# RMS sums moved into the output projections, one vector operation per convolution tap, and a reordered RWKV pair loop in a four-layer encoder

### What is the reference?

```python
def rmsnorm(x, g):
    y = x * lax.rsqrt(jnp.mean(x * x, axis=-1, keepdims=True) + RMS_EPS)
    return y * g
for i in range(4):                        # kinds: RWKV-7, Hyena, Conformer, RWKV-7
    shift, scale, gate = split(silu(c) @ mod_w[i] + mod_b[i])
    h = rmsnorm(x, norm_g[i]) * (1 + scale) + shift
    x = x + gate * (mixer(h) * silu(h @ w_gate)) @ w_out
y = rmsnorm(x, final_g)
...
# Conformer mixer
u = a * jax.nn.sigmoid(b)
u = depthwise_conv(u, dw_w, dw_b)         # 31 taps, each channel on its own
u = jax.nn.silu(layernorm(u, ln_g, ln_b))
```

### What does the change do?

Three parts, and some smaller ones that belong to them.

1. **Norm.** ACT squares each new `BX` half right after DVE has written it, and PE sums it between the output products with the squares as the stationary operand and one column of `MEAN` as the moving one (`squares`, 6 calls a tile). The sums are then token-major: 128 tokens on the partitions, 3 columns a half. Root and reciprocal act on 3 columns; DVE spreads the result into a diagonal block, and one product a half with `MEAN` brings it back to all partitions (`r_full`). Multiply, scale and shift go by halves. `out_act` no longer waits for its stores, prefetches `XO` two tiles ahead into `XOUT` (memory of its own), and loads the root's table first. In the start, PE waits for `xn_ready` before `mod_rounds`.
2. **Conformer.** One operation a tap over both streams with the padding between them (798 columns), into two accumulators by turns; two last operations add them. The gate part of `BY` moves behind tap 12.
3. **Pairs.** `L` moves right behind `ab` of the group before, is split by direction (banks `SC[1]` and `SC[0]`), writes `L1B` first and makes `LNB` on DVE; ACT's cast goes; `LN` moves behind `packR`. `packA` goes ahead of `u4`, `rate1` and `y3`. `v0`..`v7` and `V` shift. Between pairs the head norm's sums go earlier among `r4`..`r7`, and the last three operations (`gated`) come behind `L`.

```diff
-GROUP_ORDER = (... "x4", "sa3", "rate0", "v7", "u4", "modS", "p3", "rate1", "y3", "V", "packA", "modR", "ab")
+GROUP_ORDER = ("rhs0", "z1", "v0", "sa0", "packR", "x0", "v1", "p0", "modA", "KS", "u0", "v2", "rhs1", "y0", "mask0", "x1", "v3", "sa1", "mask1",
+               "u1", "v4", "modB", "p1", "BS", "lora", "x2", "v5", "rhs2", "y1", "mask2", "u2", "v6", "sa2", "decay0", "decay1", "modC", "bt", "x3",
+               "v7", "p2", "decay2", "u3", "rhs3", "y2", "decay3", "exp", "x4", "V", "sa3", "rate0", "packA", "u4", "modS", "p3", "rate1", "y3",
+               "modR", "ab", "L")
-              "y3", "ks", "r4", "r5", "ksb", "r6", "r7", "mean", "rate0", "rate1", "var", "varb", "packA", "norm", "ab")
+              "y3", "ks", "mean", "r4", "ksb", "msq", "r5", "rate0", "packA", "var", "rate1", "r6", "ab", "L", "spread", "r7", "varb", "norm", "gated")
...
+            def squares(n, k):
+                for h in range(2):
+                    pe.wait_ge(sq_ready, n * 2 * KT + 2 * k + h + 1)
+                    for c in range(3):
+                        t = h * HALF + c * P
+                        mm = pe.matmul(SC[h][:, c:c + 1], SQ[:, k % 2, t:t + P], MEAN[:, 0:1], start=(k == 0 and c == 0), stop=(k == KT - 1 and c == 2))
+                    mm.then_inc(sq_used, 1)
             def norm(l):
-                for k in range(KT):
-                    pe.wait_ge(sq_ready, n * KT + k + 1)
-                    for h in range(2):
-                        mm = pe.matmul(pj(h), MEAN, SQ[:, k % 2, tok(h)], start=(k == 0), stop=(k == KT - 1))
+                if n == 0:
+                    for k in range(KT):
+                        squares(0, k)
+                for h in range(2):
+                    pe.wait_ge(dg_ready, n * 2 + h + 1)
+                    pe.matmul((SQB, YB)[h][:, 0:HALF], MEAN, SQ[:, 0, tok(h)], start=True, stop=True).then_inc(r_full, 1)
...
                 if l == layers[0]:
+                    pe.wait_ge(xn_ready, 2 * KT)
                     mod_rounds("mod", 0, MOD_FIRST)
...
                         done(product(i * 4 + (base + s), ...), s)
+                        if i * 4 + s:
+                            squares(NRM[l] + 1, i * 4 + s - 1)
+                squares(NRM[l] + 1, KT - 1)
...
             act.wait_ge(y_ready, (n + 1) * KT)
+            xo = XOUT[l % 3]
+            act.activation(RN[:, 0, 0:1], EPSV[:, 0:1], ACT.Sqrt)
+            for j in range(-2, KT):
+                if j >= 0:
+                    for h in range(2):
+                        act.wait_ge(pj_free[h], j + (base + 2))
+                        act.activation(SQ[:, j % 2, tok(h)], BX[:, j, tok(h)], ACT.Square).then_inc(sq_ready, 1)
+                    act.dma_start(a["xs"][n][j * P:(j + 1) * P, :], BX[:, j, :]).then_inc(x_out, 16)
+                if j + 2 < KT:
+                    act.dma_start(xo[:, j % 2, 0:T], src[(j + 2) * P:(j + 3) * P, :]).then_inc(xo_in[j % 2], 16)
-            act.wait_ge(x_out, 16 * KT * (n + 1))
...
-                C.link(v.reciprocal(RS[:, :], RS[:, :]))
+                    C.link(v.reciprocal(RN[:, h, :], RN[:, h, :]))
+                    C.link(v.scalar_tensor_tensor(RX[:, h, :, :], bc(RN[:, h, :], 2, 2), float(D), bc(HSUM[:, 0:P:HEAD], 3), ALU.mult, ALU.mult))
+                    v.tensor_tensor(SQ[:, 0, tok(h)]..., bc(RX[:, h, :, :]..., HEAD, 2), bc(ID2[:, 0, :], 6), ALU.mult).then_inc(dg_ready, 1)
...
             if step == "L":
-                v.wait_ge(abm_full, q + 1)
-                C.link(v.tensor_tensor(DN, ab, bc(MAB[:, :, :], GC, 2), ALU.mult))
-                v.tensor_tensor(m4(LN[:, :, :, :]), m4(DN), eye, ALU.add).then_inc(ln_ready, 1)
-                v.scalar_tensor_tensor(m4(L1B[:, :, :, :]), m4(DN), -1.0, eye, ALU.mult, ALU.add).then_inc(l_ready, 1)
+                for d in range(2):
+                    v.wait_ge(abm_full, q * 2 + d + 1)
+                    C.link(v.tensor_tensor(DN[:, d, :, :], SC[1 - d][:, 0:GT]..., bc(MAB[:, d, :], GC), ALU.mult))
+                    v.scalar_tensor_tensor(L1B[:, d, :, :], DN[:, d, :, :], -1.0, eye, ALU.mult, ALU.add).then_inc(l_ready, 1)
+                for d in range(2):
+                    v.tensor_tensor(LNB[:, d, :, :], DN[:, d, :, :], eye, ALU.add).then_inc(lb_ready, 1)
...
                 for tap in range(CONV):
-                    for st, (t0, ln) in enumerate(STREAMS):
-                        src = CU[:, starts[st] - PADW + tap:starts[st] - PADW + tap + ln]
-                        dst = CACC[:, 0, t0:t0 + ln]
+                    if tap == GATE_TAP:
+                        ...
+                    b = tap % 2
+                    src, dst, w = CU[:, tap:tap + T + 2 * PADW], CACC[:, b, :], CV[:, tap:tap + 1]
+                    if tap < 2:
+                        ins = v.tensor_scalar(dst, src, w, None, ALU.mult)
+                    else:
+                        C.wait(last[b])
+                        ins = v.scalar_tensor_tensor(dst, src, w, dst, ALU.mult, ALU.add)
```

More of the change, by code:

```diff
@@ L55 @@
 NV_CF = CONV + 3
+GATE_TAP = 12
 NV_HY = 14
@@ L106, in __exit__ @@
         c.n = 0
-PER = {"act": {"gate": 0}, "dve": {"mod": 0, "gates": 0, "gate": 0, "pair": 73, "hy": 188, "cf": 64, "out": 0}}
+PER = {"act": {"gate": 0}, "dve": {"mod": 0, "gates": 0, "gate": 0, "pair": 76, "hy": 188, "cf": 34}}
 def trunk_program(nc, a, out, layers=(0, 1, 2, 3)):
@@ L193, in trunk_program @@
         CVA = own("CVA", [P, KT, NV_CF])
-        CACC = own("CACC", [P, 2, T])
+        CACC = own("CACC", [P, 2, T + 2 * PADW])
         alone.close()
@@ L757, in pe_between @@
                 elif not ahead:
-                    if step not in ("q", "norm"):
+                    if step not in ("q", "msq", "spread", "norm", "gated"):
                         pe_chunk(pe, J, NSG - 1, step)
@@ L1174, in act_between @@
                     act.activation(RT[:, 1, :], SQB[:, 0:12], ACT.Sqrt, scale=1.0 / HEAD, bias=EPSV[:, 1:2]).then_inc(var_rt, 1)
-                elif step == "varb":
+                elif step == "spread":
                     act.wait_ge(var_rc, J + 1)
                     act.copy(TT[:, 1, :].rearrange("p (x e) -> p x e", e=HEAD), RT[:, 1, :].unsqueeze(2).to_broadcast([P, 12, HEAD])).then_inc(var_b, 1)
-                elif step not in ("q", "bonus", "norm"):
+                elif step not in ("q", "bonus", "mean", "varb", "norm", "gated"):
                     act_chunk(act, J, NSG - 1, step)
@@ L1673, in dve_conformer @@
-                C.wait(last[1])
-                C.link(v.tensor_scalar(BD[:, bass.ds(j, 1), :].squeeze(1), CACC[:, 0, :], 0.5, CV[:, CONV:CONV + 1], ALU.mult, ALU.add))
+                    if tap == GATE_TAP:
+                        for h in range(2):
+                            v.wait_ge(cf_tanh, j * 2 + h + 1)
+                            v.scalar_tensor_tensor(BY[:, bass.ds(j, 1), tok(h)].squeeze(1), TT[:, 1, tok(h)], 1.0, CB[2][h][:, 0:HALF],
+                                                   ALU.add, ALU.mult).then_inc(cb_free[2][h], 1)
@@ new lines, in dve_conformer @@
+                    b = tap % 2
+                    src, dst, w = CU[:, tap:tap + T + 2 * PADW], CACC[:, b, :], CV[:, tap:tap + 1]
+                    if tap < 2:
+                        ins = v.tensor_scalar(dst, src, w, None, ALU.mult)
+                    else:
+                        C.wait(last[b])
+                        ins = v.scalar_tensor_tensor(dst, src, w, dst, ALU.mult, ALU.add)
+                    last[b] = C.mark(ins)
+                C.wait(last[0])
+                C.wait(last[1])
@@ L1675, in dve_conformer @@
+                for st, (t0, ln) in enumerate(STREAMS):
+                    o = t0 + 2 * PADW * st
+                    t = C.mark(v.scalar_tensor_tensor(BD[:, bass.ds(j, 1), t0:t0 + ln].squeeze(1), CACC[:, 0, o:o + ln], CV[:, CONV:CONV + 1],
+                                                      CACC[:, 1, o:o + ln], ALU.add, ALU.add))
+                C.wait(t)
                 v.sem_inc(cf_conv, 1)
```

175 lines of the change are left out of this document (75 added, 100 removed).

### What did one profiled run look like?

One profiled execution on the slowest core, in us unless ns is written; L12 is line 12 of the kernel. 1 busy time (PEld: TensorE's weight loads), 2 busy tenths in 40 slices (PEclk: granted clock), 3 DMA queues, 4 the chain that ended last, 5 costly groups with the idle time before them and its releaser, 6 DMA issues. The chain is left out here.

```text
span 4245.0 us, 96984 instructions
## 1 busy us (share of the span) xinstructions
PE 3499.3 (82%) x41452; PEld 2472.3 (58%) x41452; DVE 2101.5 (50%) x4017; ACT 1136.3 (27%) x2764; POOL 0.2 (0%) x4
## 2 busy tenths in 40 slices
PE   4978888889888859899979797387788888888977
PEld 2556766676676526666655454144466666766664
DVE  3253454354444235767761599613545544454432
ACT  2132333333233113333320200101233333333320
POOL 0000000000000000000000000000000000000000
PEclk7989998888898979999989898698899989989988
DMA  3111111110110211111102111020000000000002
GB/s 141 55 62 41 54 45 34 48 63 27 38 62 32 88 69 32 38 30 45 30 20 80 51 45 45 8 92 30 27 18 8 18 17 13 13 13 18 16 24 93
DMA packets 65781, 178.67 MB, mean 42 GB/s; under 512 B 9104, under 2 KB 22544, under 8 KB 65424
## 3 DMA queue, kind: packets, MB, share of 16 engines
q1 hardware_dynamic: 53472, 144.02, 10.2%
q10 hardware_dynamic: 11952, 29.04, 1.9%
HBM read 157.30 MB, written 15.73 MB: 41 GB/s over the span
## 5 line engine op out<-in xcount | busy, mean ns | idle before, releaser
L1624 DVE SCALAR_TENSOR_TENSOR RBF<-bank,ID 128x256 bf16<-128x256 f32 x480 | 194.0, 423 | 402.7 <-PE bank L610 396.4
L949 PE MATMUL bank<-BY,W 128*128 128x384 f32 x1024 | 340.4, 496 | 48.0 <-DVEq L1697 35.3
L808 PE MATMUL bank<-BH,W 128*128 128x384 f32 x1024 | 341.6, 489 | 6.9 <-ACT HZ L1210 6.6
L949 PEld LDWEIGHTS bank<-BY,W 128*128 128x128 f32 x1024 | 198.7, 195 | 188.4 <-DVEq L1697 35.9
L1031 PE MATMUL bank<-BH,W 128*128 128x384 f32 x768 | 261.4, 505 | 38.2 <-DMA W<-in_cf_w_in 22.9
L949 PE MATMUL bank<-BX,W 128*128 128x384 f32 x640 | 219.1, 500 | 66.4 <-DVE BX L1936 66.1
L808 PEld LDWEIGHTS bank<-BH,W 128*128 128x128 f32 x1024 | 191.3, 191 | 136.3 <-issue 15.5
L1671 DVE SCALAR_TENSOR_TENSOR CACC<-CU,CV,CACC 128x512 f32<-128x512 f32 x480 | 254.7, 611 | 0.0
L1031 PEld LDWEIGHTS bank<-BH,W 128*128 128x128 f32 x768 | 151.2, 198 | 148.3 <-issue 29.8
L771 PE MATMUL bank<-BD,W 128*128 128x384 f32 x512 | 228.5, 575 | 0.0
L730 PE MATMUL bank<-BH,W 128*128 128x384 f32 x512 | 213.0, 546 | 8.9 <-DVE BH L1936 8.9
(11 more groups left out here) (264 smaller groups left out, 6476.1 us busy)
## 6 DMA issues: line engine op xcount, KB each, us to landing
W<-in_mod_w SPq DMA_DIRECT2D x96, 512.0 KB, 3.6
W<-in_rw_w_in SPq DMA_DIRECT2D x68, 512.0 KB, 3.7
W<-in_hy_w_in SPq DMA_DIRECT2D x32, 512.0 KB, 7.0
x_scratch<-BX ACTq DMA_DIRECT2D x32, 384.0 KB, 3.4
W<-in_cf_w_in SPq DMA_DIRECT2D x24, 512.0 KB, 3.4
SQ<-x_scratch ACTq DMA_DIRECT2D x24, 384.0 KB, 4.2
W<-in_rw_w_out SPq DMA_DIRECT2D x16, 512.0 KB, 3.7
W<-in_hy_w_out SPq DMA_DIRECT2D x8, 512.0 KB, 3.5
```

Of the source, the lines that this page charges most:

```text
L808: mm = pe.matmul(pj(h), W[:, s, k, :], BH[:, k, tok(h)], start=(k == 0), stop=(k == KT - 1))
L949: mm = pe.matmul(pj(h), lhs(k), rhs(k, h), start=(k == 0), stop=(k == nk - 1))
L1624: v.scalar_tensor_tensor(RBF[:, d, :, :], xout(d), -1.0, bc(ID2[:, 1 if r < NBF else 0, :], GC), ALU.mult, ALU.add).then_inc(ir_ready, 1)
```

### What were the times without the change?

| | us |
|---|---|
| median of 3 runs | 4234.78 |
| lowest and highest run | 4233.78, 4238.66 |
| time of the profiled execution | 4246.76 |
| its span | 4245.0 |
| PE busy | 3499.3 (82%) |
| DVE busy | 2101.5 (50%) |
| ACT busy | 1136.3 (27%) |
| period of a pair in layer 3, by PE's L706 (3133.70, 3270.14, 3406.55) | 136.4 |
| last output product to all of h: Hyena, Conformer, layer 3 | 33.7, 35.0, 37.6 |
| last output product to the end of the span | 40.4 |
| start: first modulation round ends, last one ends | 34.3, 65.3 |

### What was predicted before the run?

Pairs were PE's time plus waits for DVE and ACT, the Conformer DVE's time, norms pure chain. 30 + 15 - 8 + 34 + 112 - 16 = 167 us took 4246.76 to 4080, or 4068 as median; range 4020 to 4135.

### Faster or slower?

Faster: a run takes 3.7% less time than it did.

The changed kernel takes 4079.47 us (median of 4 runs, 4074.93 to 4083.31), the one before 4234.28 beside it: ratio 0.9632, interval 0.9616 to 0.9649. Forecast were 4068, in 4020 to 4135. Its profiled execution took 4076.46, its span is 4074.7 at a mean granted clock of 0.925 (before 0.895). From profile to profile that is 170.3 us; the prediction's sum was 167.

What follows compares the result with a forecast made beforehand.

Steps and rivals of the forecast that it cites:

- Norms: Three norms between layers gain 30 us through a shorter chain; the final norm, to the end, gains 15 us.
- 12 matmul instructions in 1.36 us straight on the path: Output projections: each `squares` call takes PE 1.36 us with no slack, so six add 8.2 us to the path.
- Conformer: Tap loop: merged taps of 0.96 us, tile 36.46 to 33.35 us, no gate wait in the first; 34 us gained.
- Start: Before layer 0: modulation rounds wait until all halves of x are scaled, about 40.9; 8 us lost, bounds 4 and 12.
- Between pairs: 14 stretches: z1 starts 14.2 us behind `y3` instead of 25.25, `KS` 19.9 instead of 28.5; 8.0 us each, 112 us.
- Ends of groups 0 and 1: 16 times each: moved fillers and packing first together lose 16 us; bounds 60 lost and 15 gained.
- Fillers v6 and v7 now run earlier: End of group 0: these fillers, 2.83 us, move to where PE had no wait to fill, leaving 2.2 us before `ab`.
- Packing first: Group ends: `packA` first lets `ab` go before `u4` (0.75 us) and `rate1` (two of 0.69).
- (d): Between pairs: many waits near 1 us hold PE at 1.2 GHz; 15 us extra work a pair gives 4310 us; chance 0.02.
- (a): Between pairs: DVE's chain moves instead of shrinking, or low clock eats the gain; 4 us instead of 8, 4124 us; chance 0.20.
- (b): Projections and Conformer: `squares` at 2.25 us adds 28, Conformer gives 15 instead of 34; 4115 us; chance 0.12.
- (c): Group ends: `packA`, waiting for `y3`, holds up `u4`; each of 32 ends costs 2 us more, 4132 us; chance 0.04.

Runs made afterwards that it cites:

- squares_twice: Changed kernel with every narrow matmul of the norms' sums issued a second time into columns nobody reads; 4161.03 us, ratio 0.9817.
- start_free: Changed kernel with the first norm's roots spread into a bank the modulation rounds don't use, and no wait for `xn_ready`; 4072.00 us.
- gated_first: Changed kernel with the head norm's last three operations put ahead of `L` again at the ends of pairs; 4148.57 us.
- pairs_only: Kernel before with the pairs' part of the change alone (both orders, `L` by direction, `gated` last); 4170.59 us, ratio 0.9858.
- v_late: Changed kernel with value projections v4 to v7 and `V` back at their earlier, later-running places, in both layers; 4010.23 us.
- v67_late: Changed kernel with only v6, v7 and `V` put back, v4 and v5 staying forward; 4022.11 us.
- packa_late: Changed kernel with `packA` put back behind `y3`, in both layers; 4067.93 us.

### Why was the prediction right, and where its terms were off?

- **Norms**: right. -30.1 for -30, and -15.7 for -15. The step "12 matmul instructions in 1.36 us straight on the path" measured 1.23, and a projection grew by some 8 us as forecast; squares_twice shows that they are on the path.
- **Conformer**: right. -34.6 for -34; a tap 0.97 for 0.96, a tile 33.45 for 33.35 (the forecast's own terms add up to 33.4).
- **Start**: mis-sized, 12.2 for 8, just outside the bounds of 4 to 12. Round 0 does start at the end of the scaling, but that end is at 47.1 and not at 40.9: I did not price the squares by halves. ScalarE and TensorE alternate there, with 0.76 us of wait per half, and the sums take 20.6 us where they took 13.0. The added waits for the bank and for `xn_ready` cost 6.3 us of the whole (start_free).
- **Between pairs**: right in place and size (z1 13.8 for 14.2, where the listed terms add up to 13.7; `KS` 20.2 for 19.9). gated_first shows that the order of `gated` and `L` carries most of it. From the `KS` of one pair's last group to the first of the next, means of seven, it is 85.05 to 77.09 us in layer 0 and 77.66 to 69.54 in layer 3: 8.0 and 8.1 for 8.0. Not foreseen was VectorE's stand at the turn of its loop, 3.2 us in layer 0; it is the reason that layer 3 gained 4.3 us a pair in pairs_only and 8.3 in the whole.
- **Ends of groups 0 and 1**: the net was right, in part by luck. From `KS` to `KS`, group 0 lost 2.3 us in layer 0 and 0.5 in layer 3 (forecast 1.9 and 1.1), group 1 gained 0.9 and 0.4 (forecast 0 and 1.0). The parts were not right. "Fillers v6 and v7 now run earlier", set at 2.8 us a pair, of which 1.1 and 1.9 were to be left, costs about 4.7 in layer 3 and 3.0 in layer 0 with V (v_late, v67_late), by PE's waits and the clock together; other steps must have gained what the forecast missed there. "Packing first" in layer 3 saved 1.4 us in group 0 and lost 1.4 in group 1 (packa_late); `modR` moved a wait from `ab` to z1.
- **From profile to median**: I scaled by the 0.28% that the profiled execution of before lay above its median. That took off 12 us, which belong to one execution of before and not to the kernel (5 to 7 of them lie in layer 0), while after's profile lies 3.0 below its median of 4079.47. Less the 3.3 us by which the sum of 167 was low, this is the 11 us by which 4068 was low.
- **Rivals**: (d) has its mechanism, not its place. The clock never turned the gain, since PE waits less between pairs than it did, but it had a share in three results here: the pairs alone, the fillers, the squares. By this the traces bear out what the Trainium skill says in "TensorE: Matmul & The Clock Gate" on what is happening, that throttled is the default and activity releases it. The forecast's comfort that many short waits do less harm than few long ones did not hold at the end of group 0: waits of 0.49 and 1.98 us brought 0.85 where 1.00 had been. (a) and (b) did not come; (c) came in group 1 of layer 3 at 1.4 us and was made good in group 0.

### What carries over to other kernels?

Work that fills a wait of TensorE is worth its own time and the clock behind it: move a filler away only to where TensorE waits as well, and look at the granted clock of the place it left. When a wait is removed by putting one step first, look at the next consumer: at a group's end the sum of the waits for VectorE stayed, and what paid was the order of `gated` and `L` between pairs. Parts tested alone may fail to add up: compare stage by stage before a part is called worthless, and where the same code takes longer, look for the first instruction that comes late. A low clock beside it can be what follows, as here behind VectorE's stand at the turn of a loop.

### What did the runs show of the hardware?

- Behind the branch of its loop over the pairs VectorE stood for 3.1 to 3.4 us at six turns, waiting for nothing that the profile shows; in layer 3, with the same code of the pairs, the turns cost 3.2 us in pairs_only and 0.7 in the whole change. The same 2168 matmuls of a pair took 133 us with the stand and 126.6 without, with one stretch at 0.66 or 1.00 of the clock.
- In a projection with PE busy throughout, 12 matmul instructions of one column a product left the clock at 0.97 to 0.98, 24 brought it to 0.92 to 0.95, and cost 2.1 us a product instead of the 1.37 of their own time.
- At the end of group 0, 32 matmuls that take 1.96 us at the full clock took 2.86 behind waits of 0.49 and 1.98 us.
